# Logits of sparse attention for the second token tile: fp32 products against three fp32r passes of high and low parts

### What does this kernel compute?

```python
c = rmsnorm(ckv, kv_norm_g)                      # latents, 256 wide
...
vals, idx = lax.top_k(isc, topk)                 # per query, 64 keys
c_sel = jax.vmap(lambda cb, ib: cb[ib])(c, idx)
logits = jnp.einsum('bqhc,bqkc->bqhk', qb, c_sel) * (DSA_LATENT ** -0.5)
p = jax.nn.softmax(jnp.where(valid[:, :, None, :], logits, -jnp.inf), axis=-1)
ob = jnp.einsum('bqhk,bqkc->bqhc', p.astype(c.dtype), c_sel)
```

### What was edited?

The logits of the first token tile stay as they are. Those of the second tile become six fp32r matmuls with 256 columns, three for each of the two blocks: high q by high latent, high q by low latent, low q by high latent. For that ACT writes the high part `dsa_qhi` of the second tile's q (a copy of 128 x 256 to fp32r) at u = 0, behind its `round_unit`, waiting for `dsa_turned`. DVE writes the low part `dsa_qlo` (a subtraction of 128 x 256) at u = 0, behind its `split_unit`, waiting for `dsa_qhi_ready`. PE does the first tile's two matmuls, then waits for `dsa_qlo_ready`, then does the six. Both new tensors have one buffer.

```diff
--- before.py
+++ after.py
@@ -174,6 +174,8 @@
         ylo = sb("ylo", [P, YT, SEQ], F32R)
         chi = sb("chi", [P, 2, SEQ], F32R)
         clo = sb("clo", [P, 2, SEQ], F32R)
+        dsa_qhi = sb("dsa_qhi", [P, 2, P], F32R)
+        dsa_qlo = sb("dsa_qlo", [P, 2, P], F32R)
         mixed = sb("mixed", [P, TILES, D_MODEL])
         scratch = sb("scratch", [P, 3330])
         small = sb("small", [P, TILES, SMALL])
@@ -354,6 +356,7 @@
         iq_block, iq_taken = sem("iq_block"), sem("iq_taken")
         idx_scores, idx_relu_ready, idx_added = sem("idx_scores"), sem("idx_relu_ready"), sem("idx_added")
         dsa_fetched, dsa_turned = sem("dsa_fetched"), sem("dsa_turned")
+        dsa_qhi_ready, dsa_qlo_ready = sem("dsa_qhi_ready"), sem("dsa_qlo_ready")
         dsa_logits, dsa_negmax, dsa_exp = sem("dsa_logits"), sem("dsa_negmax"), sem("dsa_exp")
         dsa_pT_psum, dsa_pT_ready = sem("dsa_pT_psum"), sem("dsa_pT_ready")
         chi_ready, clo_ready, v_taken = sem("chi_ready"), sem("clo_ready"), sem("v_taken")
@@ -809,6 +812,9 @@
                     round_unit(PP[1], i, v)
                     s, u = v // 6, v % 6
                     h = i * 2 + s
+                    if u == 0:
+                        act.wait_ge(dsa_turned, h + 1)
+                        nc.scalar.activation(dsa_qhi[:, :, :], dsa_qT[:, :, P:], ACT.Copy).then_inc(dsa_qhi_ready, 1)
                     if u == 2:
                         act.wait_ge(dsa_negmax, h * 2 + 2)
                         for t, a, n in ((0, 0, P), (1, P, 2 * P)):
@@ -1358,6 +1364,10 @@
                     h = i * 2 + s
                     if u in (3, 5) and h < DSA_HEADS - 1:
                         turn_q(h + 1, range(8) if u == 3 else range(8, 16))
+                    if u == 0:
+                        dve.wait_ge(dsa_qhi_ready, h + 1)
+                        nc.vector.tensor_tensor(dsa_qlo[:, :, :], dsa_qT[:, :, P:], dsa_qhi[:, :, :].bitcast(F32), ALU.subtract
+                                                ).then_inc(dsa_qlo_ready, 1)
                     if u == 1:
                         dve.wait_ge(dsa_logits, h + 1)
                         steps.step(nc.vector.scalar_tensor_tensor(dsa_s, M[1][:, 0:3 * P], DSA_LATENT ** -0.5, select,
@@ -1735,10 +1745,15 @@
                     if u == 1:
                         pe.wait_ge(ylo_ready, 9)
                         pe.wait_ge(dsa_turned, h + 1)
-                        for t, a, n in ((0, 0, P), (1, P, 2 * P)):
-                            for c in range(2):
-                                last = nc.tensor.matmul(M[1][:, a:a + n], dsa_qT[:, c, t * P:(t + 1) * P],
-                                                        cT[:, c, 0:n], start=(c == 0), stop=(c == 1))
+                        for c in range(2):
+                            nc.tensor.matmul(M[1][:, 0:P], dsa_qT[:, c, 0:P], cT[:, c, 0:P],
+                                             start=(c == 0), stop=(c == 1))
+                        pe.wait_ge(dsa_qlo_ready, h + 1)
+                        for c in range(2):
+                            to = M[1][:, P:3 * P]
+                            nc.tensor.matmul(to, dsa_qhi[:, c, :], chi[:, c, :], start=(c == 0), stop=False)
+                            nc.tensor.matmul(to, dsa_qhi[:, c, :], clo[:, c, :], start=False, stop=False)
+                            last = nc.tensor.matmul(to, dsa_qlo[:, c, :], chi[:, c, :], start=False, stop=(c == 1))
                         last.then_inc(dsa_logits, 1)
                     if u == 3:
                         pe.wait_ge(dsa_exp, h * 2 + 2)
```

### What does the profiler show before the change?

One profiled execution on the slowest core, in us unless ns is written; L12 is line 12 of the kernel. 1 busy time (PEld: TensorE's weight loads), 2 busy tenths in 40 slices (PEclk: granted clock), 3 DMA queues, 4 the chain that ended last, 5 costly groups with the idle time before them and its releaser, 6 DMA issues.

```text
span 1094.1 us, 14825 instructions
## 1 busy us (share of the span) xinstructions
PE 1083.6 (99%) x5073; PEld 899.3 (82%) x5073; DVE 785.9 (72%) x1333; ACT 532.1 (49%) x701; POOL 73.0 (7%) x109
## 2 busy tenths in 40 slices
PE   9999999999999999999999999999999999999997
PEld 7898888878887888889887778888888888888886
DVE  5455566688878876667867777888788777777445
ACT  5664444545544564545445444454444444436442
POOL 0000000011111012121310000000000000000000
PEclk9999999999999999999999999999999999999999
DMA  8776666566666556667656556654655567765552
GB/s 289 193 223 194 195 194 194 178 175 175 196 176 183 168 159 193 191 174 213 197 170 190 173 162 185 210 175 132 197 172 171 145 221 257 232 197 181 194 194 109
DMA packets 114119, 205.81 MB, mean 188 GB/s; under 512 B 11228, under 2 KB 18456, under 8 KB 113688
## 3 DMA queue, kind: packets, MB, share of 16 engines
q1 hardware_dynamic: 114032, 205.21, 61.8%
q10 hardware_dynamic: 40, 0.01, 0.0%
HBM read 203.10 MB, written 2.10 MB: 188 GB/s over the span
## 4 chain that ended last, share of the span: by engine, by line
PE 95%; DVE 3%; ACT 1%; issue 0%; DMA 0%; DVEq 0%; ACTq 0%
PE stream L1488 29%; PE stream L1490 29%; PE stream L1489 29%; PE stream L1608 2%; DVE wlo L900 1%; PE mixer L1740 1%; PE stream L1609 1%; DVE area L891 1%; ACT whi L602 0%; PE mixer L1756 0%; PE mixer L1586 0%; PE mixer L1707 0%; PE mixer L1706 0%; PE mixer L1523 0%; PE mixer L1571 0%
## 5 line engine op out<-in xcount | busy, mean ns | idle before, releaser
L602 ACT ACTIVATE whi<-raw 128x1024 fp32r<-128x1024 f32 (+1 forms) x376 | 395.7, 1054 | 522.7 <-PE stream L1490 489.7
L900 DVE TENSOR_TENSOR wlo<-raw,whi 128x1024 fp32r<-128x1024 f32 (+1 forms) x376 | 457.6, 1221 | 264.8 <-ACT whi L602 261.3
L1488 PE MATMUL stream<-whi,xboth 128*128 128x512 f32 (+1 forms) x1248 | 490.7, 393 | 0.0
L1490 PE MATMUL stream<-whi,xboth 128*128 128x512 f32 (+1 forms) x1248 | 484.1, 388 | 0.0
L1489 PE MATMUL stream<-wlo,xboth 128*128 128x512 f32 (+1 forms) x1248 | 483.5, 387 | 0.0
L1488 PEld LDWEIGHTS stream<-whi,xboth 128*128 128x128 f32 x1248 | 234.3, 188 | 50.8 <-issue 5.0
L1490 PEld LDWEIGHTS stream<-whi,xboth 128*128 128x128 f32 x1248 | 234.2, 188 | 48.5
L1489 PEld LDWEIGHTS stream<-wlo,xboth 128*128 128x128 f32 x1248 | 234.5, 188 | 45.9
L1488 PE MATMUL stream<-whi,yhi 128*128 128x512 f32 x192 | 76.6, 399 | 0.3 <-DVE ylo L1330 0.3
L1490 PE MATMUL stream<-whi,ylo 128*128 128x512 f32 x192 | 74.9, 390 | 0.0
L1489 PE MATMUL stream<-wlo,yhi 128*128 128x512 f32 x192 | 74.8, 389 | 0.0
(11 more groups left out here) (250 smaller groups left out, 631.7 us busy)
## 6 DMA issues: line engine op xcount, KB each, us to landing
raw<-in_w_in SPq DMA_DIRECT2D x286, 512.0 KB, 3.7
raw<-in_w_branch SPq DMA_DIRECT2D x48, 512.0 KB, 4.7
raw<-in_w_out SPq DMA_DIRECT2D x32, 512.0 KB, 4.3
raw<-in_w_in SPq DMA_DIRECT2D x12, 256.0 KB, 3.1
mixed<-in_x SPq DMA_DIRECT2D x8, 256.0 KB, 6.6
area<-in_x SPq DMA_DIRECT2D x2, 1024.0 KB, 7.6
out<-area SPq DMA_DIRECT2D x8, 256.0 KB, 2.3
raw<-in_dsa_w_uv SPq DMA_DIRECT2D x4, 256.0 KB, 2.9
```

What stands on the lines that cost most here:

```text
L602: nc.scalar.activation(whi[:, slot, :, 0:width], raw[:, slot, :, 0:width], ACT.Copy).then_inc(whi_ready, 1)
L900: nc.vector.tensor_tensor(wlo[:, slot, :, 0:width], raw[:, slot, :, 0:width], whi[:, slot, :, 0:width].bitcast(F32), ALU.subtract).then_in ...
L1488: nc.tensor.matmul(to, left_hi[:, kt, tokens], high, start=first, stop=False)
L1490: last = nc.tensor.matmul(to, left_lo[:, kt, tokens], high, start=False, stop=final)
```

### What were the times without the change?

| what | value |
|---|---|
| time, median of 3 runs | 1096.48 us (1096.26 to 1096.68) |
| the profiled execution | 1095.85 us, its span 1094.1 us |
| PE busy | 1083.6 us, 99% of the span |
| DVE busy | 785.9 us, 72% |
| ACT busy | 532.1 us, 49% |
| POOL busy | 73.0 us, 7% |
| mean granted TensorE clock | 0.998 of full speed |
| DMA | 205.81 MB, mean 188 GB/s |

### What was predicted before the run?

PE, busy for 99% of the span, was taken to bound the kernel. Waits for DVE's low part, net of shorter work, +12.9 us, gave a 1109.4 us median; one clock fall of 1.9 made 1111.3; range 1105.5 to 1116.5.

### Faster or slower?

The kernel now needs 1.4% more time.

| | before | after |
|---|---|---|
| time, median | 1096.37 us (4 runs, 1095.80 to 1096.68) | 1111.78 us (4 runs, 1111.43 to 1112.51) |
| ratio | | 1.0143, 95% interval 1.0131 to 1.0154 |
| profiled execution | 1095.85, span 1094.1 | 1112.51, span 1110.8 |
| mean granted clock | 0.998 | 0.995 |

The account below looks back on a forecast made before the run.

Parts of the forecast that it names:

- PE's work: Second tile's logits: six fp32r matmuls at 0.11 us replace four records at 0.22; gain 0.22 us a head, 1.8 in all.
- The 0.19 us of a late stream matmul: First stream matmul behind fp32 records taken as 0.19 us late; if that went too, 1.5 us less.
- that rival's 1093.2: Faster half of the no-wait rival (0.06 in all): shorter work and no late stream matmul, 1093.2 us.
- Weight loads: Loads for the six matmuls, 0.19 us each, taken as hidden; unhidden, a loss of 2.1 us instead of a 1.8 gain.
- The sign that PE's busy time would go down: Listed check in PE's timeline: PE's busy time down, not up.
- ACT's copy: ACT's `dsa_qhi` at u = 0, 0.40 us, waiting for `dsa_turned` while ACT is idle: cost nothing.
- Even heads: Heads 2, 4, 6: PE waits for DVE's `dsa_qlo`; second stream matmul 3.24 us later each, 9.72 in all.
- Odd heads: Heads 1, 3, 5, 7: PE waits for DVE's `dsa_qlo`; second stream matmul 0.83 us later each, 3.32 in all.
- the 0.26 of the earlier trace rows: PE's delay in resuming after DVE's subtraction ends: 0.26 us taken, bounds 0 and 0.26.
- The waits together: Even heads 9.72, odd heads 3.32, head 0 -0.14: +12.9 us; as rival without a clock fall, 1109.4 us, chance 0.29.
- The clock: Pauses of 3.3 us in heads 2, 4, 6, each about one half likely to meet a fall; one taken, 1.9 us.
- The rival of the other side: DVE's low part ready when PE asks, no wait: 1094.7 us, or 1093.2; chance 0.06.

Follow-up runs that it names:

- the version ahead of the gate: Changed kernel with the low part of heads 2, 4 and 6 made ahead of the gate's four instructions and u = 0's subtraction; 1102.80 us, ratio 1.0061.
- the early version: Changed kernel with DVE's second half of the next q's transposes at u = 4, low part at u = 5 ahead of the gate; 1094.58 us, ratio 0.9985.
- The filled kernel: Changed kernel, PE's first turn written out, 13 unread stream-sized matmuls before PE's low-part wait in heads 2, 4 and 6; 1109.70 us.
- its repeat: The changed kernel run again without any edit; five executions from 1111.51 to 1115.17 us.
- the control: Changed kernel with PE's first turn written out but no filling matmuls; 1112.58 us.
- the wait alone: Changed kernel with the second tile's logits kept fp32, while high and low parts are still made and waited for; 1114.15 us, ratio 1.0166.

### Why was the prediction right?

The time came out 0.5 us from the forecast (1111.78 against 1111.3), by the mechanism that was forecast, and the experiments moved it as that mechanism asks. That it came as close as 0.5 us is in part luck, since terms that were mis-sized cancelled. Its steps, one by one:

- *PE's work*: a gain was right, its size not quite. The six are 0.12 apart, not 0.11, so they take 0.72 for 0.88; the distances give 0.17 to 0.18 a head against 0.22. The 0.19 us of a late stream matmul, which one rival added, was counted twice: the eight fp32 records and a stream matmul make 4 x 0.11 + 4 x 0.22 + 0.23 = 1.55, and the second stream matmul stood 761.07 - 759.53 = 1.54 behind the logits, so nothing is late beyond the records' own time. No run shows that rival's 1093.2. Weight loads are hidden, as the spacing in the earlier trace rows said: 0.12 where a load lasts 0.19. The sign that PE's busy time would go down failed: it rose by 3.5 us with two falls, and by 1.5 (1085.1) with waits and no fall, in the version ahead of the gate. Without waits, in the early version, it is 1083.3, 0.3 below the kernel before.
- *ACT's copy*: hidden, as forecast. It waits up to 1.1 us for the transposes, and the rounding behind it begins 0.20 us after the logits begin, as before (760.65 - 760.45; 759.73 - 759.53).
- *Even heads*: 3.24 us of wait against 763.42 - 759.97 = 3.45 forecast. *Odd heads*: 1.26 (742.21 - 740.95) in heads 1, 3, 5 and 0.84 in head 7 against 1.04. Two terms were mis-sized and nearly cancelled. PE resumes 0.06 us after DVE's end, not 0.26 (764.07 to 764.13; the 0.26 of the earlier trace rows was the wrong row to lean on, nearer my lower bound), which is 1.4 us less over seven heads. And the subtraction takes 0.83 in heads 1, 3, 5, 1.2 us more: I took the row of the same shape and did not look at what GpSimd does at that instant, though its copy follows on the same `dsa_turned`. One term was missing: behind a wait the first of the six takes 0.22, not 0.12 (764.13 to 764.35). With it an even head comes to 3.24 + 0.10 - 0.17 = 3.17, as measured.
- *The waits together*, without the clock: 12.9 forecast. The filled kernel, with nearly the same waits and no fall, is 13.2 us over the kernel before; the heads in the profile after, without the falls, give 3 x 1.18 + 3 x 3.17 + 0.79 - 0.13 = 13.7.
- *The clock*: one fall of 1.9 us forecast, from the start of the kernel. In the profiles of the changed kernel, its repeat, the control and the wait alone six of twelve pauses of the even heads met a fall, 1.6 us each. With GpSimd's copy held back it was two of three, one of them 2.7 us dear. Filling the pauses saved 2.9 us against its control; by the medians, the changed kernel lies 15.4 over the kernel before and the filled one 13.2, so the falls make about 2.2. So the price lies between one fall's and two, each cheaper than forecast. The place, behind even heads, was right; the instant was not: the earlier trace rows gave 2.6 us after PE stops, inside the pause, but seven of these eight falls came 0.7 to 1.4 us after PE had gone on, 3.8 to 4.5 after it had stopped.

By the page that the prediction named for it, "TensorE: Matmul & The Clock Gate" of the Trainium skill, section "HAM oscillation — how this bites in real kernels", a pause in every loop can mean the low clock in every loop. Here it was half of the long pauses, and none of the pauses of 1.1 us was followed by a fall in these profiles.

The rival of the other side was wrong as a forecast and right as a design: its condition, DVE free for the subtraction 0.25 us ahead of the logits, is what the early version brings about, and its price, 1094.7, is what that version measured (1094.58).

### What carries over to other kernels?

A product that becomes cheaper on the bound engine but gets its operand from another engine is priced by that engine's queue, not by the product: put the two timelines side by side and read what stands ahead of the producer at the instant the consumer asks. If the producer can be moved a step forward in its own program, try that before giving the change up; here one reordering turned +15.4 us into -1.6. And a wait on TensorE of a few us can cost more than its length, since the clock may fall; filling the pause with matmuls whose result nobody reads is a cheap test for that share.

### What did the hardware show that I had not expected?

- A DVE subtraction of two SBUF operands took 0.83 us beside GpSimd's copy and 0.42 without it. The copy took 1.52 to 1.54 us beside `split_unit`, a subtraction of two SBUF operands too, against 0.61 us beside the gate's first two instructions, which read one operand from a bank of PSUM. The Trainium skill has this in the page "SBUF — State Buffer", section "Who interferes with whom": a DVE instruction with two SBUF inputs contends with a GpSimd instruction that reads SBUF. The runs agree, and holding the copy back brought the subtraction to 0.42 in every head.
- The low clock can last longer than the pause that it follows: 3.4 us behind heads 2 and 6 of the changed kernel, whose pauses were 3.07 us, and 6.8 us (847.2 to 854.1) where it fell inside the pause. Its instant is not fixed: in seven cases it came after PE had gone on, once 2.1 us after PE had stopped, and behind the last matmul of the kernel 2.0 to 5.0 us after its end.
